# Past keys stored by page with features as rows, gathered in 32 pieces, in a decoder step on eight cores

## The chip, the cores and the metric

The kernel runs on 8 cores of one Trainium2 chip. Each core takes 128 of the 1024 prompt tokens and one of the 8 sample sequences (4 new tokens, 4096 past tokens), and none of them exchanges data with another. The metric is the device time of the slowest core in microseconds.

## The reference, cut to what matters

One layer: a mixing sub-layer with two groups of heads, an output projection, a gated convolution network and an embedding gate. The change is in the sample's attention of group A over its paged past (8 query heads, 4 key heads of 64 features, 32 pages of 128 tokens, found by a page table):

```
k_past = k_pool[page_table].reshape(bsz, past, N_KV_A, HEAD_DIM)
v_past = v_pool[page_table].reshape(bsz, past, N_KV_A, HEAD_DIM)
lf_past = logf_pool[page_table].reshape(bsz, past, N_HEADS_A)
c = cumsum(concatenate([lf_past, logf_new], axis=1), axis=1)
s = concatenate([einsum('btkgd,bskd->bkgts', qg, k_past), einsum('btkgd,bskd->bkgts', qg, k_new)]) * ATTN_SCALE
s = s + c_key[..., past:, None] - c_key[:, :, :, None, :]
p = softmax(where(mask, s, NEG_INF))
o = einsum('bkgts,bskd->btkgd', p[..., :past], v_past) + einsum('bkgts,bskd->btkgd', p[..., past:], v_new)
```

The prompt's attention (group A with forget terms, group B dilated, both over 1024 tokens) and the sample's window attention of group B (7 tiles of 128 buffered keys) run around it.

## The kernel before, in words

The order of the work on every engine is written out by hand; semaphores join the queues.

**Projection.** `jobs` holds 58 jobs: values, then keys of six blocks in three pieces each (`("K", m, q)`, 24 matmuls a piece, line 620), between them two turns of forget values and eight queries. VectorE brings keys and queries out of PSUM (`evacuate`, line 1474). The last two jobs, the last two pieces of key block 5, stand behind `score(0)` and `score(1)` (lines 891 to 895). `bank_of` gives each job its PSUM bank.

**Prompt attention.** 16 units (`UNITS`), two a pair. `score(m)` gives the logits of a pair, `bias_unit` (line 1510) adds a table and finds the maximum on VectorE, ScalarE takes the exponential (`exp`, line 1165), VectorE normalises, TensorE turns the probabilities (`turn`), VectorE and ScalarE bring them back (`turn_copy`), `weigh(m)` multiplies by the values. The tables come by SP's queue through `TABLES` = 10 slots (`load_bias`); GpSimd adds the causal triangle to the first eight (`mask_own`, line 517). Two halo rows a head go the same way in one unit of their own (`score_halo`, `exp_halo`, `turn_halo`), and GpSimd puts their columns among a pair's (`put_halo(m)`, line 578), which `weigh(m)` waits for. From pair 4 on the scores are dilated: in `score_dilated` each class of 32 queries takes two blocks of 128 keys, with an instruction for each.

**Sample attention.** Past values and keys lie in DRAM by token. A gather (`gather`, line 544) of GpSimd brings 128 rows of 8 KB, 8 slots of the past on 128 partitions, 1 MB. There are four for keys (`k_chunk`, three buffers, one of them in the place of the fourth chunk of values) and four for values, `v_loaded` counts the latter. Since keys lie by token, `turn_keys(g)` turns each of eight groups on TensorE (8 transposes, line 842), `copy_keys(g)` brings one half back on ScalarE and one on VectorE (lines 1194, 1581), and `score_past(g)` multiplies (8 matmuls of 128 columns in 4 column groups of 32, line 859) and adds the forget terms (4 matmuls with the identity, line 862). `turn_keys(0)` and `(1)` stand in the last two rounds of the pair loop, the rest behind it, between `weigh(6)`, `weigh(7)`, `score_window()` and the window's softmax. Then come the window's weighing with its values `v_w` (line 946, waits for `v_win_loaded`), the turns of the past's probabilities (line 953), the copy back of the window's output (line 960), and the weighing of the past (line 974, waits for `v_loaded`).

**SP's queue** there: wait for `score(7)`, for two stores of keys and for the small tiles, load the window's keys `kw_t` and values `v_w` (lines 457, 458), wait for the last bias, load output tiles 0 to 3, wait for `v_loaded`, load tiles 4 to 7, and so on to the weights of the network, which run through a ring of 12 slots to the end.

## Time and profile before

| | |
|---|---|
| three runs | 408.0, 409.79, 411.21 us (median 409.79) |
| the profiled execution's own time | 409.62 us |
| its span on the slowest core (core 6) | 407.8 us; all cores 402.1 to 407.8 |
| busy: TensorE | 392.7 us (96%) |
| busy: VectorE, ScalarE, GpSimd | 182.3, 137.2, 48.4 us |
| HBM read | 82.93 MB, 207 GB/s over the span |
| mean granted clock of TensorE, core 6 | 0.996 |

The profile is one execution on the slowest core; times within it are us from the start of its span. The execution's own time is 1.8 us over the span. Matmuls of 32-bit numbers appear as two instructions each, and neighbours overlap, so a busy TensorE is not one at its peak. A DMA's landing is counted from its issue.

### The profile page before, as it was taken

Reading aid. Unit: us, or ns where it says so; the run is one execution under the profiler, and the core shown is the slowest. Engines: PE = TensorE matmul, PEld = TensorE weight load, DVE = VectorE, ACT = ScalarE, POOL = GpSimd, SP = SyncE. Lnnn points to the kernel's source line nnn. Section 1 sums busy time; section 2 is a strip of 40 time slices with the busy share of each in tenths; the row PEclk is TensorE's granted clock in tenths of the full one; section 3 lists DMA queues with packets and bytes.
Section 4 is the critical chain, followed back from the end, with each engine's and each line's share of the span. In section 5 each row is a group of like instructions: output and inputs, shape, how many; then the busy total and the mean of one; then the engine's idle time right before and its main releaser. Section 6 shows DMA issues by size and latency. Waiting matters only on the chain.

```text
span 407.8 us, 8776 instructions; the slowest of 8 cores (402.1 to 407.8 us)
## 1 busy us (share of the span) xinstructions
PE 392.7 (96%) x3615; PEld 370.6 (91%) x3615; DVE 182.3 (45%) x577; ACT 137.2 (34%) x320; POOL 48.4 (12%) x86
## 2 busy tenths in 40 slices
PE   8899999999999999998998899899999999999986
PEld 8899999999999999877687659899999999999986
DVE  3473053223532111678772641476666656100174
ACT  4554755330030000455552323454333333211161
POOL 3240091040010012054210000000000000000000
PEclk9899999999999999999999999999999999999999
DMA  7949704373351159159999865999888878889501
GB/s 215 282 142 290 231 2 104 87 199 102 107 162 53 51 152 258 55 160 293 257 306 319 265 239 184 313 348 340 296 289 286 294 267 268 281 289 300 194 0 55
DMA packets 29320, 84.99 MB, mean 208 GB/s; under 512 B 4004, under 2 KB 11368, under 8 KB 27872
## 3 DMA queue, kind: packets, MB, share of 16 engines
q1 hardware_dynamic: 27552, 75.07, 58.7%
q0 software_dynamic: 1584, 9.34, 7.7%
q8 instruction: 29, 0.48, 0.5%
q14 instruction: 11, 0.09, 0.1%
q10 hardware_dynamic: 144, 0.02, 0.0%
HBM read 82.93 MB, written 1.48 MB: 207 GB/s over the span
## 4 chain that ended last, share of the span: by engine, by line
PE 88%; DVE 4%; DMA 3%; issue 2%; ACT 1%; SPq 0%; ACTq 0%; DVEq 0%
PE pp L993 34%; PE pp L620 29%; PE pp L689 4%; PE pp L678 4%; DMA w_raw<-in_w_c 2%; PE pp L1004 2%; PE pp L842 2%; PE pp L787 2%; PE pp L813 1%; PE pp L822 1%; PE pp L859 1%; PE pp L1014 1%; PE pp L758 1%; PE pp L974 1%; DMA x_in<-in_x_t 1%
## 5 line engine op out<-in xcount | busy, mean ns | idle before, releaser
L620 PE MATMUL pp<-x_hi,w_hi 128*128 128x344 f32 (+1 forms) x144 | 46.6, 324 | 0.0
L620 PE MATMUL pp<-x_hi,w_lo 128*128 128x344 f32 (+1 forms) x144 | 46.0, 319 | 0.0
L620 PE MATMUL pp<-x_lo,w_hi 128*128 128x344 f32 (+1 forms) x144 | 45.9, 319 | 0.0
L993 PE MATMUL pp<-xg,table 128*128 128x134 f32 (+1 forms) x368 | 43.4, 277 | 0.0
L993 PEld LDWEIGHTS pp<-xg,table 128*128 128x128 f32 x368 | 42.7, 189 | 0.0
L620 PE MATMUL pp<-w_hi,x_hi 128*128 128x256 f32 (+1 forms) x136 | 38.4, 282 | 0.0
L1308 ACT ACTIVATE conv<-up,taps 128x134 f32<-128x134 f32 x44 | 21.7, 498 | 49.3 <-DVE up L1785 49.3
L620 PE MATMUL pp<-w_hi,x_lo 128*128 128x256 f32 (+1 forms) x136 | 38.3, 282 | 0.0
L620 PE MATMUL pp<-w_lo,x_hi 128*128 128x256 f32 (+1 forms) x136 | 38.2, 281 | 0.0
L1168 ACT ACTIVATE probs<-probs,neg_max 128x1024 f32<-128x1024 f32 (+1 forms) x16 | 15.0, 936 | 62.6 <-DVE neg_max L1524 62.6
L993 PE MATMUL pp<-xg,tw_l 128*128 128x134 f32 (+1 forms) x288 | 33.8, 276 | 0.0
L993 PEld LDWEIGHTS pp<-xg,tw_l 128*128 128x128 f32 x288 | 33.3, 189 | 0.0
L1791 DVE SCALAR_TENSOR_TENSOR conv<-up,taps,conv 128x134 f32<-128x134 f32 x88 | 31.2, 355 | 2.7 <-ACT conv L1308 1.2
L1458 DVE TENSOR_TENSOR kp<-pp,rstd_bc 128x344 f32<-128x344 f32 (+1 forms) x18 | 9.3, 514 | 49.0 <-PE pp L620 49.0
L620 PEld LDWEIGHTS pp<-x_hi,w_hi 128*128 128x128 f32 x144 | 27.1, 188 | 0.8 <-issue 0.7
L620 PEld LDWEIGHTS pp<-x_lo,w_hi 128*128 128x128 f32 x144 | 27.1, 188 | 0.1
L620 PEld LDWEIGHTS pp<-x_hi,w_lo 128*128 128x128 f32 x144 | 27.1, 188 | 0.0
L620 PEld LDWEIGHTS pp<-w_hi,x_hi 128*128 128x128 f32 x136 | 25.7, 189 | 0.9 <-ACT v_b L1119 0.4
L620 PEld LDWEIGHTS pp<-w_hi,x_lo 128*128 128x128 f32 x136 | 25.6, 188 | 0.0
L620 PEld LDWEIGHTS pp<-w_lo,x_hi 128*128 128x128 f32 x136 | 25.5, 188 | 0.0
L1784 DVE TENSOR_TENSOR up<-pp,rs 128x130 f32<-128x130 f32 x44 | 12.9, 293 | 24.8 <-PE pp L993 24.8
L1107 ACT ACTIVATE w_hi<-w_raw 128x512 fp32r<-128x512 f32 (+1 forms) x23 | 13.6, 623 | 28.9 <-PE pp L620 25.3
(281 smaller groups left out, 711.3 us busy)
## 6 DMA issues: line engine op xcount, KB each, us to landing
table<-in_w_up SPq DMA_DIRECT2D x22, 512.0 KB, 5.9
tw_l<-in_w_up SPq DMA_DIRECT2D x16, 512.0 KB, 6.4
w_raw<-in_w_kv SPq DMA_DIRECT2D x20, 256.0 KB, 6.8
x_in<-in_x_rows SPq DMA_DIRECT2D x8, 512.0 KB, 8.5
table<-forget_rows SPq DMA_DIRECT2D x8, 512.0 KB, 7.4
table<-in_w_down SPq DMA_DIRECT2D x8, 512.0 KB, 4.9
x_in<-in_x_t SPq DMA_DIRECT2D x6, 514.0 KB, 10.1
table<-in_w_out SPq DMA_DIRECT2D x6, 512.0 KB, 18.9
```

Source lines behind the costliest of these rows:

```text
L620: ins = nc.tensor.matmul(out, a[p], b[q], start=first and part == 0, stop=last and part == 2)
L678: last = nc.tensor.matmul(pp[:, bank, 0:T], w_q_of(m)[:, k * P:(k + 1) * P], x_own[:, k, :], start=(k == 0), stop=(k == KT - 1))
L689: nc.tensor.matmul(pp[:, t, 0:V_COLS[0]], x[:, k, t * P:(t + 1) * P], w[0][:, k, 0:V_COLS[0]], start=(k == 0 and x is x_hi and w is w_hi), ...
L787: last = nc.tensor.transpose(pp[:, turn_bank((u, e)), b * P:(b + 1) * P], probs[:, u % 4, b0:b0 + P], ident[:, :])
L842: last = nc.tensor.transpose(pp[:, 2 + a, i * P:(i + 1) * P], k_chunk(c)[:, g % 2 * 4 + i, a * P:(a + 1) * P], ident[:, :])
L993: last = nc.tensor.matmul(out, slot_of(i)[:, k, :], moving[:, k, :], start=(first and k == 0), stop=(last_part and k == kn - 1))
L1107: nc.scalar.activation(w_hi[c % 2][:, 2 * i:2 * i + 2, 0:w], w_raw[:, n % 4, :, 0:w], ACT.Copy)\
L1168: nc.scalar.activation(row, row, ACT.Exp, bias=neg_max[:, u % 4:u % 4 + 1], scale=-1.0, accum_out=denom[:, u % 4:u % 4 + 1]).then_inc(sem( ...
L1308: nc.scalar.activation(conv[:, j % 6, :], up[:, j, 2:UW], ACT.Identity, scale=taps[:, 2, j:j + 1], bias=taps[:, 3, j:j + 1]).then_inc(sem( ...
L1458: nc.vector.tensor_tensor(kp[:, m, c0:c1], pp[:, bank_of(n), 0:c1 - c0], rstd_bc[:, c0:c1], ALU.mult)\
L1784: nc.vector.tensor_tensor(up[:, j, 0:HALO + OWN], bank[:, 0:HALO + OWN], rs[:, 1, 0:HALO + OWN], ALU.mult)
L1791: nc.vector.scalar_tensor_tensor(out=conv[:, j % 6, :], in0=up[:, j, tap:tap + T], scalar=taps[:, tap, j:j + 1], in1=conv[:, j % 6, :], op ...
```

## The change

The keys' pool is laid out by page with features as rows: page n is 128 rows (a feature of a pair of heads) of 256 numbers (pair, slot, quarter of the page), so gathered keys need no turn. Two tiles of 16 pages, `kt_early` (in the place of table slots 6 to 9, where the window's values also go later) and `kt_late`, take 32 gathers, one a page, of 128 rows of 1 KB. GpSimd issues the first 16 from key block 3 on, two ahead of each mask; four of the others follow the gather of forget values and twelve stand in threes between `put_halo(2)` to `put_halo(5)`; all four gathers of values come behind them. `turn_keys` and `copy_keys` go. The scores of a half of the past are 8 matmuls of 512 columns (a view in runs of four numbers), the forget terms 32 matmuls of 64 columns; half 0 stands in the last two rounds of the pair loop, half 1 behind `score_window`. The window's values are loaded after `past_scored` 1, behind output tiles 0 to 3. The bias tables have 6 slots instead of 10. Six jobs, not two, stand among the first scores, all halo scores but the last block behind them. `score_dilated` takes its two blocks in one matmul of 256 columns. The two exponentials of the past write in pieces of 64 columns, and all turns of them wait for both. ScalarE makes three of the six copies of sample queries. Two small tables (`pages`, `part`) are loaded for the addresses.

```diff
-TABLES = 10
+TABLES = 6
+LAST_BANKS = [6, 7, 4, 5, 6, 7]
...
             load_bias(0)
-            for m in range(4, PAIRS):
+            for m in range(4, 6):
+                load_q(m)
+            sp.wait_ge(sem("w_lo_ready"), 4 * CHUNKS)
+            for u in range(1, 3):
+                load_bias(u)
+            for m in range(6, PAIRS):
                 load_q(m)
             sp.wait_ge(sem("projected"), job_at[("Q", PAIRS - 1, 0)] + 1)
-            sp.wait_ge(sem("w_lo_ready"), 4 * CHUNKS)
-            for u in range(1, 6):
-                load_bias(u)
-            for u in range(6, TABLES):
+            for u in range(3, HEADS + 2):
                 load_bias(u)
...
             sp.dma_start(kw_t[:, :, :], d["k_win"]).then_inc(sem("k_win_loaded"), 16)
-            sp.dma_start(v_w[:, :, :], d["v_win"]).then_inc(sem("v_win_loaded"), 16)
             sp.wait_ge(sem("biased"), UNITS)
             for i in range(4):
                 load_tile(i)
+            sp.wait_ge(sem("past_scored"), 1)
+            sp.dma_start(v_w[:, :, :], d["v_win"]).then_inc(sem("v_win_loaded"), 16)
             sp.wait_ge(sem("v_loaded"), 64)
...
+            def gather_keys(h, first, last):
+                for j in range(first, last):
+                    n = h * HALF_PAGES + j
+                    gather(kt_half[h][:, j, :], d["pool_k"], pages[:, n:n + 1], f"kt_loaded{h}")
...
+            pool.wait_ge(sem("projected"), job_at[("K", 3, 2)] + 1)
             for u in range(1, HEADS):
+                gather_keys(0, 2 * u - 2, 2 * u)
                 mask_own(u)
+            gather_keys(0, 2 * HEADS - 2, HALF_PAGES)
...
-            for c in range(2):
-                gather(flat(k_chunk(c)), d["pool_k"], c, k_loaded(c)[0])
+            gather_keys(1, 0, 4)
...
-            gather(flat(k_chunk(2)), d["pool_k"], 2, k_loaded(2)[0])
-            put_halo(2)
-            for i in range(3):
+            for i in range(4):
+                gather_keys(1, 4 + 3 * i, 7 + 3 * i)
+                put_halo(2 + i)
+            for i in range(2):
                 gather_values(i)
-                put_halo(3 + i)
-            for m in range(6, PAIRS):
-                put_halo(m)
-            pool.wait_ge(sem("k_turned"), 4)
-            gather(flat(k_chunk(3)), d["pool_k"], 3, k_loaded(3)[0])
-            pool.wait_ge(sem("k_turned"), 12)
-            gather_values(3)
+                put_halo(6 + i)
+            for i in range(2, 4):
+                gather_values(i)
...
-                        for piece, tile in enumerate((r, 4 + r // 2)):
-                            nc.tensor.matmul(pp[own, banks[s], piece * P:(piece + 1) * P], queries[s][:, own],
-                                             keys[s][:, tile * P:(tile + 1) * P], start=True, stop=True)
+                        blocks = keys[s].rearrange("p (b n) -> p b n", n=P)[:, r:r + near + 1:near, :]
+                        nc.tensor.matmul(pp[own, banks[s], 0:2 * P], queries[s][:, own], blocks, start=True, stop=True)
...
+            def score_past(h):
+
+                pe.wait_ge(sem(f"kt_loaded{h}"), 16 * HALF_PAGES)
+                pe.wait_ge(sem("small_built"), 7)
+                pe.wait_ge(sem("biased"), UNITS - 2)
+                keys = kt_half[h].rearrange("p j (a s r) -> p a s j r", a=2, r=4)
                 for a in range(2):
                     for c in range(4):
-                        nc.tensor.matmul(pp[groups[c], g // 4, cols], q_s_a[:, a, :], k_t[:, g % 2, a, c * P:(c + 1) * P],
+                        nc.tensor.matmul(pp[groups[c], h, :], q_s_a[:, a, :], keys[:, a, c:SLOTS - 3 + c:4],
                                          start=(a == 0), stop=False)
...
+            def forget_scores(h):
+
+                pe.wait_ge(sem("past_biased"), HEADS)
+                n = P // 2
+                for s in range(SLOTS):
+                    last = nc.tensor.matmul(pp[groups[s % 4], h, s // 4 * n:(s // 4 + 1) * n], bias_past[:, s, :],
+                                            ident[:, h * n:(h + 1) * n], start=False, stop=s >= SLOTS - 4)
                 last.then_inc(sem("past_scored"), 1)
...
+            job(JOBS - 6)
             score(0)
+            job(JOBS - 5)
+            job(JOBS - 4)
+            job(JOBS - 3)
+            score(1)
             job(JOBS - 2)
-            score(1)
+            job(JOBS - 1)
             score_halo(range(KEY_BLOCKS - 1))
-            job(JOBS - 1)
             turn(0)
...
                     score_new()
-                    turn_keys(0)
+                    score_past(0)
                 else:
-                    turn_keys(1)
+                    forget_scores(0)
                 turn(2 * m + 1)
 
 
-            score_past(0)
             weigh(PAIRS - 2)
-            turn_keys(2)
+            weigh(PAIRS - 1)
+            score_window()
             score_past(1)
...
+            forget_scores(1)
```

On VectorE the order behind the projections becomes: evacuate 52, bias 0 and 1, evacuate 53, normalise 0 and 1, evacuate 54 and 55, bias 2 and 3, evacuate 56, normalise 2 and 3, evacuate 57, then the halo.

## Rows read from the trace of the kernel before

**Rows 1.** The page, part 4: shares of the chain that ended last.

```profile
PE 88%; DVE 4%; DMA 3%; issue 2%; ACT 1%; SPq 0%; ACTq 0%; DVEq 0%
```

**Rows 2.** The chain by time: start us, us, what.

```profile
146.27 15.06 PE pp L620 x96
...
210.22 1.02 PE pp L842 x8
...
214.84 0.57 PE pp L859 x16
215.41 0.22 PE pp L862 x8
...
240.54 1.86 PE pp L974 x32
```

**Rows 3.** Stretches: us, busy PE, PEld, DVE, ACT, POOL, clock, DMA share, GB/s.

```profile
161.00:176.00 15.00, 15.00 (x131) 12.54 (x129) 7.92 (x16) 4.93 (x9) 0.46 (x1) 1.00 0.24 70
...
199.00:205.00 6.00, 5.15 (x84) 3.84 (x80) 4.05 (x15) 2.45 (x7) 1.49 (x4) 1.00 1.01 363
...
214.00:225.00 11.00, 9.38 (x183) 7.54 (x181) 2.74 (x5) 3.03 (x14) 1.02 (x1) 1.00 1.00 320
```

**Rows 4.** Timeline of VectorE, then ScalarE, behind the projections: start, us, what.

```profile
181.53 1.21 DVE L1524 CUSTOM_DVE_ANT_0 probs<-pp,table 128x1024 f32<-128x1024 f32 x1
...
179.01 1.15 ACT L1174 ACTIVATE bias_past<-bias_past,neg_max 32x1024 f32<-32x1024 f32 x1 [0.98 <-DVE neg_max L1508]
```

**Rows 5.** Timeline of GpSimd.

```profile
147.70 0.19 POOL L534 COPY q_halo<-qp 64x8 f32<-64x8 f32 x1
...
179.12 1.16 POOL L545 DMA_INDIRECT lf_past<-in_pool_f,row_ids  x1 [0.66 <-issue]
180.58 1.15 POOL L545 DMA_INDIRECT k_c<-in_pool_k,row_ids  x1 [0.30 <-issue]
...
184.36 1.19 POOL L583 COPY probs_t<-halo_t 128x32 f32<-128x32 f32 x2
...
189.30 1.06 POOL L545 DMA_INDIRECT v_c<-in_pool_v,row_ids  x1 [0.55 <-issue]
...
230.72 1.00 POOL L545 DMA_INDIRECT v_c<-in_pool_v,row_ids  x1 [14.51 <-PE pp L842]
```

**Rows 6.** Timeline of SP's queue.

```profile
207.44 0.33 SPq L457 DMA_DIRECT2D kw_t<-in_k_win  x1
...
209.78 27.03 SPq L450 DMA_DIRECT2D table<-in_w_out  x5
```

**Rows 7.** Timeline of TensorE.

```profile
186.47 1.99 PE L813 MATMUL pp<-probs_t,v_a 128*64 128x130 f32 x32
...
195.27 0.71 PE L736 MATMUL pp<-kp,qp 64*32 64x128 f32 x32
...
236.07 1.49 PE L946 MATMUL pp<-v_w,probs_b 128*32 128x512 f32 x11
...
237.93 1.22 PE L953 MATMUL pp<-ident,probs 128*128 128x128 f32 x8
...
239.47 1.08 PE L960 MATMUL pp<-same_row,out_b 128*128 128x32 f32 x8 [0.20 <-DVE out_b L1709]
```

**Rows 8.** DMA issues at 215.2, 230.7 and 176.0: size, median us to landing.

```profile
k_c<-in_pool_k,row_ids POOLq DMA_INDIRECT x1, 12.6
...
v_c<-in_pool_v,row_ids POOLq DMA_INDIRECT x1, 5.7
...
bias_win<-in_bias_win SPq DMA_DIRECT2D x1, 128.0 KB, 2.2
```

**Rows 9.** The start: TensorE behind an idle time, then stretches as in rows 3.

```profile
14.93 1.37 PE L689 MATMUL pp<-w_hi,x_hi 128*128 128x264 f32 x8 [1.85 <-DVE w_lo L1336]
...
16.00:17.00 1.00, 1.00 (x7) 1.00 (x6) 0.95 (x1) 0.02 (x1) 0.00 (x0) 0.50 1.04 323
...
19.00:20.00 1.00, 1.00 (x9) 1.00 (x9) 0.80 (x1) 1.00 (x3) 0.72 (x1) 0.89 0.87 312
```

More of the change, by code:

```diff
@@ L262, in bank_of, with last_in_bank @@
     def bank_of(n):
+        if n >= JOBS - len(LAST_BANKS):
+            return LAST_BANKS[n - JOBS + len(LAST_BANKS)]
         return (n + 6) % 8 if n >= job_at[("K", 1, 0)] else n % 8
+    def last_in_bank(bank):
+        return max(n for n in range(JOBS) if bank_of(n) == bank)
     def earlier_in_bank(n):
@@ L393, in _ @@
                 load_w(n)
-            for name, to in (("ids", ids), ("id_base", id_base), ("after", after), ("new_tri", new_tri),
+            for name, to in (("ids", ids), ("id_base", id_base), ("pages", pages), ("part", part), ("after", after), ("new_tri", new_tri),
                              ("new_mask", new_mask), ("same_row", same_row), ("tri", tri),
@@ L440, in _ @@
                 sp.dma_start(to[:], d[name]).then_inc(sem("tail_loaded"), 16)
-            for u in range(TABLES, TABLE_LOADS):
+            for u in range(HEADS + 2, TABLE_LOADS):
                 load_bias(u)
@@ L569, in _ @@
+            nc.gpsimd.memset(q_s_a[:, :, :], 0.0).then_inc(sem("small_step"), 1)
+            nc.gpsimd.memset(q_s_b[:, :], 0.0).then_inc(sem("small_step"), 1)
+            pool.wait_ge(sem("small_step"), 7)
+            for a in range(2):
+                nc.gpsimd.tensor_copy(sample_rows_a(0, a), qp[half(0), 2 * a:2 * a + 2, HALO + OWN:T]).then_inc(sem("small_built"), 1)
+            nc.gpsimd.tensor_copy(sample_rows_b(0), qp[half(0), KV_A:, HALO + OWN:T]).then_inc(sem("small_built"), 1)
             nc.gpsimd.tensor_copy(k_new[:, :, :], kp[:, :, SEQ:TOK]).then_inc(sem("small_built"), 1)
-            gather(flat(lf_past[:, :, :]), d["pool_f"], 4, "past_loaded")
@@ L720, in _ @@
                 values(0, t, KT - 1, t).then_inc(sem("projected"), 1)
-            pe.wait_ge(sem("consts_loaded"), 64)
-            pe.wait_ge(sem("x_own_ready"), KT)
-            for n in range(8, JOBS - 2):
+            for n in range(8, JOBS - len(LAST_BANKS)):
                 job(n)
@@ L744, in score @@
                 if m == 0:
-                    for n in range(JOBS - 2):
-                        if bank_of(n) < 4 and earlier_in_bank(JOBS - 1 - (7 - bank_of(n))) <= n:
-                            wait_evacuated(pe, n)
+                    for bank in range(4):
+                        wait_evacuated(pe, last_in_bank(bank))
                 elif m <= PAIRS_A:
@@ L1169, in exp, with build_sample @@
                                      scale=-1.0, accum_out=denom[:, u % 4:u % 4 + 1]).then_inc(sem("exped"), 1)
+            def build_sample():
+                act.wait_ge(sem("small_step"), 7)
+                for a in range(2):
+                    nc.scalar.copy(sample_rows_a(1, a), qp[half(1), 2 * a:2 * a + 2, HALO + OWN:T]).then_inc(sem("small_built"), 1)
+                nc.scalar.copy(sample_rows_b(1), qp[half(1), KV_A:, HALO + OWN:T]).then_inc(sem("small_built"), 1)
             def exp_halo():
@@ L1492, in _ @@
             dve.wait_ge(sem("x_own_ready"), KT)
-            for n in range(job_at[("K", 0, 0)], JOBS - 2):
+            for n in range(job_at[("K", 0, 0)], JOBS - len(LAST_BANKS)):
                 evacuate(n)
```

200 lines of the change are left out of this document (73 added, 127 removed).

## The prediction, made before the changed kernel had run

> **What bounds the kernel now.** I read the page first: TensorE holds 88% of the chain that ended last [rows 1], and by the page's first part it is busy for 96% of the span. So most of the 407.8 us can't move by this change, which touches only the end of the projections, the attention and the sample's attention over its past (about 146 to 245 us). In the chain by time I looked for what the past keys cost there: eight turns of keys of 1.02 us and eight score products of 0.57 + 0.22 us lie on the path (one of each stands in [rows 2], six of the eight scores come behind the pair loop), and the products with the past values follow at 240.54. Then the table by stretch: the DMA engines are full, 1.00 and 1.01, in two stretches between 199 and 225 us, but at 0.24 from 161 to 176 [rows 3]. TensorE and the DMA are therefore both close to their limits in the part that is changed, and the sum needs a ledger of each.
>
> **The sum for TensorE.** The turns of the past go: 8 x 1.02 = 8.2 us [rows 2], with two copies of keys for each on VectorE and ScalarE. Of the products, 64 of 128 columns become 16 of 512, the same columns. The nearest row is the window's weighing, 8 matmuls (16 instructions) of 32 x 512, from 236.07 to 237.93 = 1.86 us [rows 7]; so a half of the past takes 1.86, both 3.7 against 8 x 0.57 = 4.6. The new moving operand is read in runs of four numbers; no row shows that, so it costs between nothing and, if the read ran at half speed, another 1.86 a half; it turns out to be hidden, below. The forget terms go from 64 instructions of 128 columns (27 ns each) to 128 of 64: 64 a half, at 14 ns (by columns) to 27 ns (if the instruction sets the pace); the dilated scores start one each 20 ns [rows 7], so I take 1.3 us a half. The dilated scores with two blocks in one instruction issue half as many: between 0 and 0.3 of 0.65 us each, I take 0.2, four times.
>
> **The end of the projections.** Six key jobs of 3.77 us [rows 2] with scores 0 and 1 between them end at 172.7 us (146.2 + 22.6 + 3.9) instead of 175.4, but 2.3 us of halo scores then come after them, not before. On VectorE the normalisations 2 and 3 (about 1 us each) leave the queue behind the last job; what comes late next is the exponential of the halo on ScalarE (1.15 us and its read), which they used to cover. Following the queue, unit 4 is biased 0.8 us earlier (181.9 for 182.7 [rows 4]). TensorE then runs without idle time, so 0.8 us is what this part brings. ScalarE's three small copies of queries stand behind the halo's copy and ahead of the exponential of unit 5, which starts only at 183.7; they are covered.
>
> **GpSimd.** A gather costs it 1.00 to 1.16 us and 0.3 to 0.66 between two, 1.45 us apart whether its rows are of 1 KB or 8 KB [rows 5]. From 147.9 it runs 14 gathers with seven masks (2 x 1.45 + 0.55: 24.2 us) and two more, to 175.0, then the memsets, three copies instead of six, the gather of forgets, four of keys and the two stores, to 185.8; the first halo columns are put at 186.4, where the first weighing can start by the other engines at 185.6 and started at 186.47 [rows 7]. So the 0.8 us is just used up there and given back to the queue behind it later; I count it, and 1 us against it stays in the range. No mask is late: mask 3 comes at 159, unit 3 needs it at 166. In the pair loop there are three gathers (4.4 us) between halo columns that are wanted every 5.6 us [rows 5]: covered. But these twelve gathers move 131 KB each, 1.6 MB in 19 us, and the values, 4 x 1.05 MB, stand **behind** them. Before, the four were requested from 189.3 (two more by 200.5) to 230.7 [rows 5]; now the first waits for columns 5 of the halo (205.8) and is requested at 207.4, the others at 210, 214.4 and 216.
>
> Taking these together, the loop, whose end the row at 214.84 marks [rows 2], ends at 214.84 - 0.8 - 0.8 + (1.86 - 1.02) + (1.3 - 0.87) = 214.5. After it TensorE has two weighings (2.5), the window (2.0), half a past (1.86 + 1.3): 222.2. The window's softmax, VectorE's two maxima and the exponentials follow in 6 us, the last turns, the copy back of the window and the products with the values would start at about 228.5 instead of 240.54. **If nothing else were late, this change would bring 12 us.**
>
> **The ledger of the DMA.** The request for the window's keys waits for score 7 and comes at 206.2 instead of 207.44 [rows 6]. From then on have to land: window keys 1.83 MB, four output tiles 2.10 (requested at about 208.5), window values 1.83 (now asked for after forget scores 0, 213.5, but behind the tiles in the same queue), and past values 4.19: 9.96 MB. The rate with both kinds of queue at work was 320 GB/s; of the gathers alone, 363 [rows 3]. Data flow about 2.2 us after a request [rows 8], so from 208.4. How the two queues share is read from the gather of keys at 215.2: issued beside SP's loads, it took 12.6 us, where one alone took 5.7 [rows 8]; 1.05 MB in 12.6 less 2.8 of latency is 107 GB/s, a third of 320. Hence SP's queue gets 213: its 5.77 MB end at 208.4 + 27.1 = **235.5**, the window values last of them. By then the gathers have moved 2.9 MB, and the remaining 1.3 take 3.6 us alone: past values at **239.1**.
>
> TensorE waits for the window values in front of the window's weighing, ahead of the last turns in its queue, so the wait doesn't overlap them. It stands nearly idle from about 223 to 235.5. What that does to the clock is shown at the start of the trace: idle for 1.85 us behind 12.4, the granted clock was 0.50 from 16 to 19 us, the lower of its two levels (1.2 for 2.4 GHz), and full again after 3.2 us at that level [rows 9], which costs 1.6 us. From the start of the weighing to the products with the past values: 1.86 + 1.25 for the turns + 1.08 for the copy back [rows 7] + 1.6 = 5.8, so 241.4, with the past values there since 239.1. Before it was 240.54. What follows is unchanged (the next tiles are loaded once the values have landed, 239.1 for 236.4, and needed at 254). So +0.9 us on the profiled execution's own time of 409.62: **410.5 us**; the median of the three runs is 409.79, so +0.2%. The 12 us are turned into a wait for DMA.
>
> The Trainium skill speaks against my way of sharing. In "DMA: Bandwidth & Descriptors", section "Queues, rings and completion order", each DMA engine is said to take turns between its queues a packet at a time, which would give the gathers as much as SP's queue or more. The row of 12.6 us speaks for less; the first rival is what it would mean.
>
> **Rivals.** *An even split* (slower). If each queue gets 160 GB/s while both have work, the past values end at 208.4 + 26.2 = 234.6, and SP's remaining 1.58 MB at 363 only at 239.0. The window values are then last, and TensorE needs 5.8 us more: 244.8, or +4.3 us; with a rate of 300 together, +6. So about 414 to 416. It decides once the gathers get more than some 45%. For it speaks that each gather has large rows; against it the 12.6 us.
>
> *GpSimd late* (slower). If the gathers take longer beside VectorE's long copies (the trace has 1.00 to 1.16 us next to a busy VectorE, so against it), 21 gathers ahead of the first halo columns each pass their delay on to the first weighing: 0.3 us each are 6 us, about 416.
>
> *The DMA is faster* (faster). With 363 GB/s throughout the total ends at 235.8 and the window values at 232.2; without the clock's fall the products with values start at 236.4, -4.1 us: 405.5. With the fall, 407.
>
> *The DMA isn't in the way* (faster): 12 us less, 397.6. It needs 9.96 MB in 20 us, 498 GB/s, which no stretch shows; only an error of mine in the order of requests would give it.
>
> **How the numbers follow.** My forecast with its terms' bounds (the shares from a quarter to 40%, 0 to 1.6 us of clock, GpSimd up to 1 us late) spans 407 to 413: chance 0.48. The even split 0.17, GpSimd late 0.09, the fast DMA 0.18, DMA out of the way 0.08. This kernel's runs differ by about 1% (408.0 to 411.2), so that is the bound of what can be told from no change. Faster by over 1% (under 405.7): half of the fast DMA's case and all of the last, with a little of my own, 0.24. Slower by over 1% (over 413.9): most of the two slow cases and a little of mine, 0.26. Same: 0.50. The range 403.5 to 416 leaves out the 12 us gain and the far end of GpSimd's case.
>
> **What the profile after would show.** No key turns; 16 products of past keys, 8 in 1.86 us; key gathers 1.45 us apart, in twos, from 148 us on; the loop's last turn ending near 214.5; the DMA light from 187 to 205 and full from 208 to 239; one long idle time of TensorE, about 12 us, ahead of the window's weighing, released by the load of window values, a granted clock of 0.5 behind it; products with the past values at about 241. I am wrong if that idle time is short or absent, if it is released by the gathers of values, or if the first weighing starts after 188.

## The result and the profile after

The changed kernel took 421.88 us in its profiled execution, where the kernel before took 409.62; over the runs the ratio is **1.0316, 95% interval [1.0275, 1.0358]**, some 13 us slower. Executions in which the cores of a die run at a lower granted clock than the other's are left out of every ratio and mean here, two of this kernel's four among them. The forecast was 410.5 us with a range to 416, so both the size and the conclusion "about the same" were wrong.

The page's part 4 for the kernel after, beside [rows 1]: the share of DMA in the chain rose from 3 to 8%, and a share appears that the page can't name.

```profile
PE 81%; DMA 8%; DVE 5%; issue 3%; ACT 2%; another core or an unknown queue 1%; DVEq 0%; ACTq 0%
```

The chain by time, on the slowest core (core 1; start us, us, what):

```profile
172.74 2.29 PE pp L780 x40
...
180.32 2.06 another core or an unknown queue
...
187.01 3.83 PE pp L768 x16
...
202.07 2.02 another core or an unknown queue
...
216.16 1.85 PE pp L854 x16
...
221.60 0.43 issue
...
223.87 22.76 DMA v_w<-in_v_win
246.68 3.64 PE pp L942 x16
...
252.79 1.86 PE pp L970 x32
```

The products with the past values start at 252.79, where they started at 240.54 in [rows 2]: 12.3 us later, all of the difference, and the rest of the kernel behind them is as long as before. The longest piece of the chain is one transfer, 22.8 us from the request for the window's values to their landing; TensorE waits for it for the last 12.1 us (L942 is their weighing, 3.64 us at half the clock for 1.86). Ahead of it stand two waits of 2 us for which no engine of this core is the cause, and a score product of 3.83 us for 1.93 (granted clock 0.5 there).

SP's queue on the same core. Its last row is the next output tile, which waits for the past values: it gives the moment when these had landed.

```profile
212.99 0.33 SPq L468 DMA_DIRECT2D kw_t<-in_k_win  x1
...
223.87 0.33 SPq L473 DMA_DIRECT2D v_w<-in_v_win  x1
238.81 0.33 SPq L461 DMA_DIRECT2D table<-in_w_out  x1
```

The request for the window's keys comes at 213.0 (forecast 206.2). From there the past values take 25.8 us (forecast 32.9) and the window's values 33.7 (forecast 29.3): **the past values, forecast to land last, landed 8 us ahead of the window's.**

Stretches of this core, columns as in [rows 3]: TensorE's granted clock is at its lower level ahead of the first weighing; through most of the pair loop the DMA does little (a share of 0.22), and then it is full.

```profile
187.00:190.00 3.00, 2.99 (x14) 2.47 (x16) 1.77 (x4) 1.23 (x2) 2.42 (x2) 0.50 0.85 176
...
193.00:213.00 20.00, 19.50 (x246) 13.75 (x244) 14.86 (x53) 11.15 (x30) 12.30 (x18) 1.00 0.22 62
225.00:235.00 10.00, 7.38 (x182) 5.43 (x176) 4.96 (x23) 1.74 (x9) 0.00 (x0) 1.00 0.98 305
```

GpSimd, beside [rows 5]: the gathers are 1.28 us apart instead of my 1.45, and the four of values start at 211.63.

```profile
177.46 1.01 POOL L539 DMA_INDIRECT kt_late<-in_pool_k,pages  x1 [0.27 <-issue]
...
186.54 0.35 POOL L597 COPY probs_t<-halo_t 128x32 f32<-128x32 f32 x2 [3.92 <-ACT halo_t L314]
...
211.63 1.09 POOL L539 DMA_INDIRECT v_c<-in_pool_v,row_ids  x1 [0.30 <-issue]
```

The cores differ. The fastest, core 6 (span 409.0), looks like the forecast, its long idle time included (TensorE by time, beside [rows 7]; the bracket is the idle time before and its releaser):

```profile
235.75 2.78 PE L942 MATMUL pp<-v_w,probs_b 128*32 128x512 f32 x11 [11.66 <-DMA v_w<-in_v_win]
...
241.62 1.93 PE L970 MATMUL pp<-v_c,probs_a 128*32 128x256 f32 x32
```

It agrees by two errors that cancel: its window keys are requested at 203.7, 2.5 us ahead of my 206.2, and its window values land 32.0 us later, not 29.3. In the profiled execution the cores of die 0 (cores 0 to 3) are slower than those of die 1:

```profile
die 0 (median of its cores): 417.8 us, clock 0.971
die 1 (median of its cores): 413.6 us, clock 0.974
```

### The profile page after: what moved, and what is told of

Same layout as the page of the kernel before. It is cut to its first block, busy times and chain, and to the rows that moved or that the text cites. A ratio compares the mean times of both kernels' runs of the same rounds, so it can differ in the third digit from the quotient of the medians.

```text
span 420.1 us, 8475 instructions; the slowest of 8 cores (409.0 to 420.1 us)
## 1 busy us (share of the span) xinstructions
PE 390.0 (93%) x3455; PEld 364.5 (87%) x3455; DVE 177.8 (42%) x569; ACT 133.1 (32%) x315; POOL 77.4 (18%) x113
## 4 chain that ended last, share of the span: by engine, by line
PE 81%; DMA 8%; DVE 5%; issue 3%; ACT 2%; another core or an unknown queue 1%; DVEq 0%; ACTq 0%
PE pp L989 33%; PE pp L631 28%; DMA v_w<-in_v_win 5%; PE pp L702 4%; PE pp L691 3%; DMA x_in<-in_x_t 3%; PE pp L1000 2%; PE pp L768 2%; DVE probs L1517 1%; PE pp L799 1%; PE pp L1010 1%; PE pp L970 1%; PE pp L942 1%; PE pp L780 1%
## 5 line engine op out<-in xcount | busy, mean ns | idle before, releaser
L1764 DVE TENSOR_TENSOR up<-pp,rs 128x130 f32<-128x130 f32 x44 | 12.9, 293 | 24.9 <-PE pp L989 24.8
```

Of the source, the lines that this page charges most:

```text
L1764: nc.vector.tensor_tensor(up[:, j, 0:HALO + OWN], bank[:, 0:HALO + OWN], rs[:, 1, 0:HALO + OWN], ALU.mult)
```

## The experiments

A first group concerns the DMA, a second the cores of one die, a third TensorE's short instructions. "Ratio" is always the time over that of the kernel before on the same chip; the kernel after was not run again on the chips of the experiments, so it is compared with them by its ratio, 1.0316. A table of the spans by die stands behind the second group.

### The order and the sharing of the transfers

**Past values earlier.** Within the loop, a gather of values ahead of each three of keys:

```diff
             for i in range(4):
+                gather_values(i)
                 gather_keys(1, 4 + 3 * i, 7 + 3 * i)
                 put_halo(2 + i)
             for i in range(2):
-                gather_values(i)
...
-            for i in range(2, 4):
-                gather_values(i)
```

> The changed kernel with the gathers of values 0 to 3 moved ahead of the four groups of three key gathers in the pair loop. Theory 1 (the loss is the DMA's idle time in the loop, paid back as the wait for the window's values): the values move between 186 and 210 us, the window's values land about 24 us earlier than the wait asks at most, some 5.8 MB after score 7 instead of 10, so near 226 on the fastest core; the wait before the window's weighing falls from 12 us to under 3 and the time to 400 to 405. Theory 2 (the loss is in the pair loop itself): 1 us or so comes back, 418 or more. GpSimd has 5.8 us of gathers a pair against a pair's 5.6, so up to 2 us may be lost in the loop.

Ratio 1.006 [1.0031, 1.0089], between the two theories. On the fastest core the window's weighing starts at 227.05 behind a wait of 0.5 us, as theory 1 has it, but the time did not fall to 400 to 405: the spans are 404.0 us on one die and 409.4 on the other, and the slowest core sets the time.

**Window values ahead of the tiles.** SP's load of `v_w` and its wait for `past_scored` stand before tiles 0 to 3:

```diff
+            sp.wait_ge(sem("past_scored"), 1)
+            sp.dma_start(v_w[:, :, :], d["v_win"]).then_inc(sem("v_win_loaded"), 16)
             sp.wait_ge(sem("biased"), UNITS)
             for i in range(4):
                 load_tile(i)
-            sp.wait_ge(sem("past_scored"), 1)
-            sp.dma_start(v_w[:, :, :], d["v_win"]).then_inc(sem("v_win_loaded"), 16)
```

> The changed kernel with the load of the window's values ahead of output tiles 0 to 3 in SP's queue. If the order in SP's queue sets the wait: 2.1 MB fewer ahead of it, the window's values land 6 to 9 us earlier, then the past values (last to land, about 239 on the fastest core) set the end: 3 to 5 us less than the changed kernel. If the two queues' shares set it, the gathers of values gain what the tiles lose and nothing moves by more than 1 us.

Ratio 1.0095 [1.0048, 1.0141]: by the ratios some 9 us less than the kernel after, where 3 to 5 were expected, so the order in SP's queue matters more than I thought. Now TensorE waits for the past values instead (core 0):

```profile
229.42 2.78 PE L942 MATMUL pp<-v_w,probs_b 128*32 128x512 f32 x11 [0.82 <-DMA v_w<-in_v_win]
...
239.00 1.51 PE L970 MATMUL pp<-v_c,probs_a 128*32 128x256 f32 x12 [4.15 <-DMA v_c<-in_pool_v,row_ids]
```

**Both moves.**

> Both moves together: values gathered from 187 us on, window's values loaded ahead of the tiles. By the ledger of the DMA nothing but the window's keys and values, 3.7 MB, has to land between score 7 and the window's weighing, which is 12 us: the wait goes, and the kernel should come to the 12 us gain that I worked out for a free DMA, less what the loop loses: 398 to 404 us. If the pair loop on cores 0 to 3 is held up by small gathers for 7 us, 405 to 410 instead.

Ratio 0.9988 [0.9942, 1.0034]; a second time on another chip 1.0016 [0.9966, 1.0067]. That is the second branch of the expectation, with one die held up (see below). So the two moves bring back all that the change had lost, 3% of 410 us, and nothing of TensorE's work was altered for it. On its fastest core, 2, the products with values start at 228.74, where the prediction put them at "about 228.5" if nothing else were late; the other seven cores reach them between 231.2 and 241.7.

```profile
228.74 1.93 PE L968 MATMUL pp<-v_c,probs_a 128*32 128x256 f32 x32
```

**How the queues share.** The DMA's view by queue gives packets, MB and share of the engines' time in a stretch. First the kernel before, in the two stretches (216 to 220, 220 to 224 us) behind the gather of keys from which I had read "a third":

```profile
q1 hardware_dynamic: 92, 1.28, 97.1%
q0 software_dynamic: 2, 0.02, 1.7%
...
q0 software_dynamic: 91, 0.75, 61.2%
q1 hardware_dynamic: 88, 0.48, 31.6%
```

The kernel after, core 1, from 218 to 224 us (window keys beside past values) and from 227 to 236 (output tiles beside past values):

```profile
q1 hardware_dynamic: 93, 1.33, 68.7%
q0 software_dynamic: 74, 0.52, 29.5%
...
q0 software_dynamic: 254, 1.83, 66.6%
q1 hardware_dynamic: 251, 0.95, 32.4%
```

The packets are as many on both sides (91 and 88, 254 and 251) where both queues have work throughout. (From 218 to 224 they are 93 and 74, since the gathers moved only 19 in the first 2 us; from 220 on it is 52 and 55.) The bytes go by the size of the packets: 14.3 KB for the window keys, some 7 to 8 KB for the gathers, about 4 KB for the tiles. And the gather of 12.6 us had moved next to nothing for its first 5 us. To test this, the window values in **seven loads of 128 rows of 2 KB**, in the kernel that has them ahead of the tiles:

```diff
-            sp.dma_start(v_w[:, :, :], d["v_win"]).then_inc(sem("v_win_loaded"), 16)
+            for t in range(WIN_TILES):
+                sp.dma_start(v_w[:, t, :], d["v_win"][:, t, :]).then_inc(sem("v_win_loaded"), 16)
```

> The kernel with the window's values loaded ahead of the output tiles, but in seven loads of 128 rows of 2 KB instead of one of 128 rows of 14 KB; the same bytes in the same place of SP's queue. Theory 4 (a DMA engine takes a packet of each kind of queue in turn, so the bytes are shared as the sizes of the packets): beside gathers of 8 KB rows the load has a fifth of the bytes instead of two thirds, some 62 GB/s; the values land 20 to 22 us after their request instead of 14.3 (235 us instead of 229.5 where the request is at 215), with as many packets of SP's queue as of the gathers' in each stretch. Rival (SP's queue has a fixed share, a third or two thirds of the bytes, whatever is in it): they land 13 to 16 us after the request, as with one load.

From 221 to 230 us on its core 1, and TensorE's row on its core 0, where the request stands at 214.69:

```profile
q0 software_dynamic: 289, 2.11, 81.4%
q1 hardware_dynamic: 290, 0.53, 19.1%
```

```profile
234.51 2.78 PE L943 MATMUL pp<-v_w,probs_b 128*32 128x512 f32 x11 [6.03 <-DMA v_w<-in_v_win]
```

289 packets against 290, a fifth of the bytes, and 19.8 us from the request to the weighing (expected 20 to 22) instead of 14.3; ratio 1.0173 [1.0106, 1.024], against 1.0095 with one load. A fixed share of a queue is ruled out. In the Trainium skill, "DMA: Bandwidth & Descriptors", section "Queues, rings and completion order", a DMA engine changes between its queues at the bounds of packets, a rule that the prediction weighed and took as a rival; the counts of packets in these traces agree with it.

### The cores of one die

In the kernel after, ScalarE and VectorE of cores 0 to 3 wait, one to five times a core and mostly for 2 us and more, for a signal for which the trace names no engine of the core ("remote"); cores 4 to 7 have none of it (ScalarE of core 1):

```profile
199.07 0.59 ACT L322 COPY probs_t<-pp 128x512 f32<-128x512 f32 x1 [3.32 <-remote]
...
204.84 0.59 ACT L322 COPY probs_t<-pp 128x512 f32<-128x512 f32 x1 [2.41 <-remote]
```

From the first weighing to the last scores ("the loop" below) these cores took 19.4 to 20.8 us, the others 18.6 to 18.9. More is lost ahead of it, beside the four gathers between 176 and 181: from the end of the projections to the first weighing these cores took 15.5 to 18.1 us, the others 13.2 to 14.9.

**No late gathers, order as after.** Half 1 of the keys by one load of SP (fixed pages in this and all kernels below that load directly, so group A's output for the sample is another):

```diff
+            sp.dma_start(kt_late[:, :, :], d["pool_k"][0:HALF_PAGES * P, :].rearrange("(j p) e -> p j e", p=P)).then_inc(sem("kt_loaded1"), 16)
...
-            gather_keys(1, 0, 4)
...
-                gather_keys(1, 4 + 3 * i, 7 + 3 * i)
```

> The changed kernel with the second half of the past keys brought by one direct load of SP (2.1 MB, behind the small tables) in place of GpSimd's 16 small gathers; the load takes the first 16 pages of the pool, not the sequence's, so that part of the sample's attention is over other keys. The gathers of values stay where they are. Theory 1 (the small gathers in the pair loop hold up the cores of one die): the waits of 2 us for a signal from elsewhere in the pair loop go on cores 0 to 3, the past's first scores start near 206 to 209 us on all cores instead of 213 to 216, and the wait for the window's values stays; about 410 to 412 us. Theory 2 (the stalls come from the new order of projections and scores, or from the turned products): they stay and the time is 420 or more.

Ratio 1.0219 [1.0074, 1.0364]: the waits are gone, the loop takes 18.6 to 18.8 us on all eight cores and the stretch ahead of it 13.1 to 14.9, but some 9 of the 13 us of loss stay, with the order of the transfers of after (410 to 412 us were expected). As a theory of the whole loss it fell; as one of a part it held. Then **the same with both moves, by one load and by sixteen loads of 128 KB**:

> Both moves of the last kernel (window values ahead of the output tiles, past values gathered within the pair loop) stay; the late half of the past keys now comes by one load of SP ahead of the last bias tables (fixed pages instead of those of the page table, so the sample's output of group A is not the reference's) and the sixteen small gathers between 177 and 205 us are gone. Theory 1 (the small gathers hold up the cores of one die): with them gone the slower die, 405 to 409 us of span against 398 to 402 on the other, falls to the other's level, no engine of it waits 2 us for a signal between 176 and 210, and the ratio to the kernel before is 0.980 to 0.985. Theory 2 (that die is slower for a reason of the chip, whatever the kernel gathers): the difference of 6 us between the dies stays and the ratio is 0.995 to 1.00.

> As the first kernel of this batch, but the late half of the past keys comes by sixteen loads of SP, each of 128 rows of 1 KB, the size of one small gather (fixed pages again). If what holds up a die is GpSimd's way of gathering, this is as fast as with one load, 0.98 to 0.985. If it is many small transfers of 1 KB rows beside the loop, the 6 us between the dies come back and the ratio is 0.995 to 1.00.

Ratios 0.9951 [0.9915, 0.9986] and 0.9878 [0.9834, 0.9921], both dies alike (within 1 us of mean span). So the difference between the dies goes, as theory 1 has it, but neither ratio is in its range: the second is just above it, the first is that of theory 2. Why one load of 2.1 MB is dearer than sixteen was not followed up.

**Eight small gathers more in the kernel before**, three behind the gather at `put_halo(2)`, three and two behind the next ones:

```diff
+            small = d["pool_k"].rearrange("n (a e) -> (n a) e", e=KV_W)
...
+                    gather(v_c[:, 2 * CHUNK_SLOTS + j, :], small, j % 4, "past_loaded")
...
+                if i == 2:
+                    pool.wait_ge(sem("past_loaded"), 16 * 9)
```

> The kernel before with eight more gathers of GpSimd, 128 rows of 1 KB each, among the halo columns of pairs 2 to 4 (186 to 200 us); their data are overwritten by the past values. Theory 1 (small gathers hold up one die): the cores of one die get 2 to 4 us longer than the other's, with waits of TensorE's signals of about 2 us on VectorE and ScalarE there, ratio 1.005 to 1.01. Theory 2: the cores of both dies stay equal as in the kernel before (407 on all), ratio 1.00 to 1.003, since GpSimd has room for them.

Ratio 1.0166 [1.0121, 1.0212]. In the profiled execution the loop took 22.0 to 27.0 us on cores 0 to 3 and 18.8 to 19.4 on cores 4 to 7, with the same waits (ScalarE of core 2):

```profile
201.91 0.59 ACT L313 COPY probs_t<-pp 128x512 f32<-128x512 f32 x1 [5.28 <-remote]
```

The ratio is above what either theory said, and the expected 2 to 4 us between the spans of the dies did not come: the mean spans are 411.1 and 410.9 us, both 4.6 above the kernel before. The edit has a second effect: its last lines let GpSimd go on only when the small gathers have landed, and behind the loop TensorE of core 7 waits 5.7 us, of core 6 1.5 us, for the columns that GpSimd then puts late (core 7):

```profile
218.45 2.37 PE L833 MATMUL pp<-probs_t,v_b 128*64 128x130 f32 x32 [5.73 <-POOL probs_t L588]
```

So the ratio isn't a measure of the gathers alone; the loop is the cleaner witness, since no wait of TensorE in it on cores 0 to 3 ends with GpSimd. What this run shows is that the "remote" waits and the longer loop come with added gathers, in a kernel that had neither.

**What about a gather does it?** Sixteen gathers of 16 rows of 8 KB; sixteen plain loads on GpSimd's own queue; 1024 columns set by GpSimd and no transfer; eight gathers with the other eight pages by SP:

```diff
+                    gather(rows, d["pool_k"].rearrange("(n a) e -> n (a e)", a=8), part[0:16, 0:1], "kt_loaded1")
```

> Both moves stay; the sixteen late gathers of keys stay where they are, each with the same 131 KB, but as 16 rows of 8 KB in place of 128 rows of 1 KB (other data, so the sample's output of group A is not the reference's). If it is the number of GpSimd's gathers that holds up a die, nothing changes against the kernel with both moves: one die 4 to 7 us slower, ratio 0.995 to 1.00. If it is the number of rows of them, both dies come to 399 to 401 us of span and the ratio is that of the kernel with sixteen direct loads, 0.985 to 0.99.

```diff
+                        pool.dma_start(kt_late[:, j, :], d["pool_k"][j * P:(j + 1) * P, :]).then_inc(sem("kt_loaded1"), 16)
```

> The kernel with both moves; the sixteen late gathers of keys are plain loads on GpSimd's own queue (software descriptors, but fixed pages, so no indices) in the same places. If it is the indexed form that holds up a die, both dies come to 398 to 401 us and the ratio is 0.985 to 0.99; if any transfer that GpSimd describes does it, one die stays 4 to 8 us slower and the ratio is 0.995 to 1.005.

```diff
+                        nc.gpsimd.memset(kt_late[:, j % 4 * 4:j % 4 * 4 + 4, :], 0.01).then_inc(sem("kt_loaded1"), 1)
```

> The kernel with both moves; in place of each of the sixteen late gathers GpSimd sets 1024 columns of the same tile to a number (the late half of the past keys is not the input's), with no transfer. If a busy GpSimd beside VectorE is enough, one die stays 4 to 8 us slower; if it takes a transfer described by GpSimd, both dies come to 398 to 401 us and the ratio is 0.985 to 0.99.

```diff
+            for j in range(HALF_PAGES // 2, HALF_PAGES):
+                sp.dma_start(kt_late[:, j, :], d["pool_k"][j * P:(j + 1) * P, :]).then_inc(sem("tail_loaded"), 16)
...
-            gather_keys(1, 0, 4)
+            gather_keys(1, 0, 2)
...
-                gather_keys(1, 4 + 3 * i, 7 + 3 * i)
+                gather_keys(1, *((2, 4), (4, 6), (6, 7), (7, 8))[i])
```

> The kernel with both moves; eight of the sixteen late pages come by direct loads of SP ahead of the last bias tables (fixed pages), eight by gathers (two ahead of the stores, six among the halo columns). If each gather adds its own delay, the difference of the dies falls from 4 to 8 us to 2 to 4 and the ratio to 0.99 to 0.995; if there is a number of gathers from which on it begins, the difference stays or is gone.

The first kept its slower die (loop 21.6 to 25.9 us against 18.9; two executions of 412.2 and 417.2 us beside 411.9, no ratio), so neither the number of rows in a gather nor which pages are read is the cause: its rows are fixed ones too. The plain loads gave **0.9848 [0.9784, 0.9912]** with equal dies. Half the gathers gave 0.9874 [0.9804, 0.9945], with no such wait in the loop and mean spans of 399.1 and 396.5 us; this difference of 2.6 us fits a delay per gather (2 to 4 us) as well as a number from which on it begins, so the run doesn't decide between them. GpSimd's columns gave 1.0126 [1.0083, 1.017], but by another way, on all cores: VectorE's normalisation, 754 ns before, stands behind them.

```profile
L1530 DVE TENSOR_SCALAR probs<-probs,recip 128x1024 f32<-128x1024 f32 x3 | 7.1, 2374 | 0.1
```

(The Trainium skill, "SBUF — State Buffer", section "SBUF: two separate sides", has VectorE, in its two-port modes, and GpSimd lock each other out of one pair of ports for a whole instruction; 2374 ns for 754 agrees.) VectorE's operations beside gathers are of nearly the usual length (this normalisation 774 ns on core 1 of the kernel after), so this lock isn't what the gathers do.

**The control on one chip, and the gathers spread out.** Both moves again, plain loads again, and a version that computes the reference, with two gathers in each of six rounds instead of three in four:

```diff
             for i in range(4):
                 gather_values(i)
-                gather_keys(1, 4 + 3 * i, 7 + 3 * i)
+                gather_keys(1, 4 + 2 * i, 6 + 2 * i)
                 put_halo(2 + i)
             for i in range(2):
+                gather_keys(1, 12 + 2 * i, 14 + 2 * i)
                 put_halo(6 + i)
```

> The kernel with both moves (window values ahead of the output tiles, past values gathered within the pair loop), unchanged, beside the two next ones on one chip: 0.995 to 1.002, one die 4 to 7 us slower than the other.

> The kernel with both moves again, as the control for the two others on one chip: 0.995 to 1.005, one die 4 to 8 us slower than the other.

> The sixteen late pages by plain loads on GpSimd's queue (fixed pages), as in the run at 0.9848, now beside its control. If the indexed form is what holds up a die: both dies equal, 0.980 to 0.99, while the control has a slower die. If the last chip was merely a good one: control and this kernel are alike.

> The kernel with both moves, computing the reference; of the twelve late gathers among the halo columns two stand in each of six rounds of the pair loop (186 to 212 us) instead of three in each of four. Eight gathers plus the values' four left both dies equal, sixteen plus four did not: if it is their rate that counts, three a round instead of four, the slower die gains 4 to 8 us and the ratio is 0.985 to 0.99; if it is their number between 175 and 212, nothing changes.

The spans by die, of the control, then of the plain loads:

```profile
die 0 (median of its cores): 400.8 us, clock 0.989
die 1 (median of its cores): 405.3 us, clock 0.989
```

```profile
die 0 (median of its cores): 399.4 us, clock 0.991
die 1 (median of its cores): 398.0 us, clock 0.991
```

Plain loads 0.982 [0.9786, 0.9853], the loop 18.6 to 19.2 us on all cores; the control (a single execution of 410.25 us beside 411.9, no ratio) took 21.8 to 24.8 us for it on die 1. **Spread gathers: 0.9932 [0.9888, 0.9976]**, short of the expected 0.985 to 0.99, with a loop of 20.3 to 20.8 us on the slower die: more than half of the loop's delay is gone. The stretch ahead of the first weighing, whose four gathers this leaves where they were, still takes 16.6 to 17.5 us there, against 13.1 to 14.8 on the other die. The times of this kernel, 408.5 to 411.0 us, are not clear of the control's; the loop is what shows the gain. It computes the reference and is the fastest kernel here that does, 0.7% under the kernel before.

Mean span of a core, us (the kernel before 405 to 408 on either die in each batch):

| kernel | chip | die 0 | die 1 |
|---|---|---|---|
| the kernel after | its own | 417.8 | 413.2 |
| the kernel before with eight small gathers | 5 | 411.1 | 410.9 |
| no late gathers, order as after | 4 | 415.0 | 415.6 |
| past values earlier | 4 | 404.0 | 409.4 |
| window values first | 4 | 406.4 | 411.0 |
| both moves | 4, 1 | 400.0, 399.3 | 406.6, 406.7 |
| both, one load of SP | 5 | 400.6 | 399.7 |
| both, sixteen loads of SP | 5 | 398.9 | 398.4 |
| both, gathers of 16 rows | 1 | 400.9 | 407.6 |
| both, plain loads of GpSimd | 15, 9 | 397.1, 399.0 | 396.8, 398.0 |
| both, half the gathers | 15 | 399.1 | 396.5 |
| both, gathers spread | 9 | 400.1 | 403.8 |

### TensorE's short instructions

In most cores of the kernels with 64 forget terms in a row TensorE loses 1 to 3 us in or close to them, put down to "issue" (three times 0.43 us in the chain above). Two attempts to place them among the products of 512 columns:

```diff
                         nc.tensor.matmul(pp[groups[c], h, :], q_s_a[:, a, :], keys[:, a, c:SLOTS - 3 + c:4],
                                          start=(a == 0), stop=False)
+                        for s in range(16 * a + c, 16 * a + 16, 4):
+                            last = nc.tensor.matmul(pp[groups[c], h, s // 4 * n:(s // 4 + 1) * n], bias_past[:, s, :],
```

> Both moves stay, and the forget terms of a half (64 short instructions) are issued four pairs at a time between the score products of 512 columns, both in the place where the forget terms stood. Theory 3 (TensorE's instructions run out when 64 of them take 20 ns each): the 1 to 3 us that TensorE loses inside the forget terms go, on every core, and the ratio falls by 0.5 to 0.8% against the same kernel with the terms in one block (0.9988), to 0.991 to 0.994. Rival: the loss is not of the short instructions but of the DMA load at that time, then it moves to another place and the ratio stays at 0.997 to 1.00.

```diff
...
+                    for s in range(16 * a, 16 * a + 16):
+                        last = nc.tensor.matmul(pp[groups[s % 4], h, s // 4 * n:(s // 4 + 1) * n], bias_past[:, s, :],
```

> Both moves stay; the forget terms of a half now follow its score products sixteen at a time with the column groups in turn (four groups at once, as in the kernel after, not one group after another as in the attempt that took 0.6 us for each product), the whole of half 0 where its score products stood. The request for the window's values comes 3 us earlier. Theory 3: TensorE's instructions run short after some 50 short ones in a row; with products of 512 columns between them the 1 to 3 us lost there go: ratio 0.99 to 0.995, 0.5% under the kernel with both moves. Rival: the loss is of a stretch of time and moves to the next instructions; then the ratio is that of the kernel with both moves within 0.2%.

The first failed on its own form. Ratio 1.0258 [1.0168, 1.0347]: with the four forget terms of one column group behind each product, a product no longer runs beside those of the other groups; the starts below are 1.12 us apart for a pair of them, about 9 us a half, where products and terms together take 3.0 in turn (core 4):

```profile
212.37 0.62 PE L854 MATMUL pp<-kt_early,q_s_a 128*32 128x512 f32 x1
212.42 0.33 PE L857 MATMUL pp<-ident,bias_past 128*32 128x64 f32 x3
...
213.49 0.62 PE L854 MATMUL pp<-kt_early,q_s_a 128*32 128x512 f32 x1
```

With the groups in turn, sixteen terms behind four products: 1.0031 [0.9985, 1.0078] beside 1.0016 for the control. The gaps stay, 0.9 to 2.4 us at the last terms of half 1 on all eight cores. Theory 3 fell. The rival's ratio held, but the gap did not move to other instructions as it had it; what causes it stays open. The kernel before has such gaps too, among other instructions: 3.4 us in three on core 6 and none on cores 4, 5 and 7.

## Why the prediction was wrong, step by step

**TensorE's sum: right in its terms, too large as a gain.** A half of the past takes 1.85 us (forecast 1.86), read in runs of four numbers at no extra cost. The forget terms take 1.1 us a half for my 1.3, with the gaps above on top, which I hadn't foreseen. The loop and all behind it lead to 228.74 on one core where nothing interferes (forecast 228.5). But the 12 us were reckoned from core 6 of the kernel before, which reached the products with the past values last of the eight (240.5; the others 234.8 to 240.1) and had 3.4 us of gaps. With both moves and plain loads, where neither the DMA nor a held-up die is in the way, the mean span of a core is 8.3 to 8.6 us under the kernel before, and the time 6 to 7 us.

**End of the projections: right in time** (172.74; forecast 172.7). That the GpSimd columns then come at 186.54 on core 1 (forecast 186.4) is luck. GpSimd's gathers are 1.28 us apart, not 1.45, so it had issued its stores by 182.6 (forecast 185.8), and it waited 3.92 us for ScalarE, which was itself held up. On core 6 the columns come at 182.1 and the first weighing at 184.2, 1.5 us ahead of forecast.

**GpSimd: "covered" is the first step that failed.** "In the pair loop there are three gathers between halo columns: covered", and the four ahead of the first weighing likewise. They are, on GpSimd; what I never costed is what they do to the other engines of one die, a term that stood at nothing. Core 1's first weighing starts at 190.7 for 185.7 and its window keys are asked for at 213.0 for 206.2: **6.8 us**, 5.0 of them ahead of the loop, where TensorE's granted clock also fell to 0.5, and 1.8 in it. Not all of the 6.8 is shown to be the gathers': over the four cores of a die that request comes at 210.9 in the mean, on the other die at 205.7, so the dies differ by 5.1 us, and the rest is the spread from core to core, which the kernel before has too (204.8 to 209.9). Runs that take the late gathers away or make them plain loads remove the difference between the dies, and one that adds gathers to the kernel before brings the waits in. My rival "GpSimd late" had a delay ahead of the first weighing, but from its own queue; that isn't what happened.

**The ledger of the DMA: the second step that failed, by its reading.** The bytes (9.96 MB), the rate (305 to 312 GB/s for my 320) and the order within SP's queue were right. Wrong was "How the two queues share is read from the gather of keys at 215.2": its 12.6 us were 5 us of standing before its first packets and then more than half of the bytes, not a third throughout. By the sizes of the packets, window keys against values give SP about two thirds of the bytes (I estimate 205 of 320 GB/s), tiles against values one third (107). Worked out so from my own request at 206.2, the keys need 8.9 us, the remaining values 14.8 more, so the past values land at 232.1, 25.9 us after the request (core 1: 25.8). SP has 2.35 MB left then, 6.6 us at the 358 GB/s that it got alone on core 1 from 240 to 245, so the window values land at 238.7, 32.5 after (core 1: 33.7, core 6: 32.0). (The 2.2 us after which I let data flow are the time to the landing of a 128 KB load in [rows 8]; on core 6 the first packets of the window keys moved 1.3 to 2.3 us after their request, on core 1 some 4.8.) Core 1's 33.7 against my 29.3 is 4.4 us, of which this working explains 3.2; its rate, 312 GB/s in the mean from 214.8 on where the working has 329, is the rest. It is the rival "even split" almost to the number (window values at 239.0), which I had at 0.17, though not its mechanism: what is split evenly is the packets, not the bytes.

**The clock behind the long wait: right.** The weighing took 3.64 us for 1.86, 1.8 us for my 1.6.

**The sum.** 6.8 (loop late) + 4.4 (transfers) + 0.2 (from the weighing to the products 6.1 us for 5.8, less a tenth by which my 241.4 was rounded up) = 11.4 us on top of 241.4, which gives 252.8. The even split alone would have been within the range; the late loop alone gives 417, just above it, and I had given each a case of its own and none to their sum.

**Open.** Why an indexed gather of GpSimd, of 128 or of 16 rows, holds up the engines of one die and not of the other, and which die it is (0 in the profile of after and on chip 5, 1 on chips 1, 4 and 9), no run tells. Half as many gathers, or more thinly spread, help.

## To carry to other kernels

When a change shifts a transfer of a megabyte behind others, write down for each stretch which kinds of packets meet and of what size: the queue with the large rows gets the bytes, and a load that is needed first mustn't queue behind small-rowed ones. Read a share from packets in a stretch in which both queues really flow, never from one transfer's time from issue to landing. Replacing few large gathers by many small ones is costed on all engines and all cores, not only on GpSimd, and the slowest core's time is a sum of what goes wrong there, so rivals that can coincide need a case in which they do. The chain of the slowest core also holds what only that core suffered: before a gain is reckoned from it, compare it with the other cores.

## What the runs showed of the hardware

- Where gathers of GpSimd and loads of SP both have work, they move as many packets: 289 against 290 in 9 us, with 81% of the time for the larger ones.
- An indexed gather of 131 KB costs GpSimd 1.01 us and the next stands 0.27 behind. With sixteen of them within 35 us the mean spans of the two dies differ by 4.6 to 7.4 us in the kernel after and with either move or both; with plain loads of the same size on the same queue by at most 1 us.
- GpSimd setting 1024 columns (0.9 us each) beside VectorE's normalisations makes these 2374 ns instead of 754.
- Products of 512 columns into four column groups are 1.85 us for 16 instructions in turn, but some 0.6 us each when four short ones of the same group stand behind each product.
